# FFN-out's first two items take the last pair's chunks last; the beginning and the first pairs are reordered; the norm scale is made on ScalarE

### Which function is being tuned?

```
x += 0.5 * swiglu(rmsnorm(x)) @ w_out        # FFN 0, D_FF = 2816
x += token_mix(rmsnorm(x))                   # projection, short conv and pooling, projection
x += cross_attention(rmsnorm(x), K/V of rmsnorm(mem))
x += 0.5 * swiglu(rmsnorm(x)) @ w_out        # FFN 1
rmsnorm(x) = x * rsqrt(mean(x*x) + 1e-6) * gain
```

### Which lines change?

What it does:

- FFN-out: item 0 runs over all chunks but the last pair's two, then item 1 over the same, then item 0's and item 1's last two. Item 1 waits for its slot's last reader. In the last pair of a group (`ends`) ScalarE and VectorE finish the last results before the weight splits h+9 and h+10, and `last_result` is folded in.
- Norm scale: ScalarE reads the mean square from PSUM, takes the logarithm with bias EPS, and then the exponential of -0.5 times it. VectorE's `rms` is gone. The square root of the memory norm at the start and of the last norm stay.
- First pairs: ScalarE copies mid1 first, then the third form; the wait for the added squares stands before mid2; `rms` stands behind the copy of mid5. Squares of odd and even chunks go to other tiles (`sq_forms`) where forms are made. VectorE's split h+4 stands before the third form.
- Beginning: the first four forms and split 0 stand before the memory copies; the gains of layer 0 are copied before the x tiles; the squares and their sums move from before the first pair into it, behind the late forms and last values.
- Weight sums ahead of pairs: one each with items 3, 4, 5 and 6; before, one with item 4, two with 5, one with 6.

The core of the diff:

```diff
@@ scalar
-            def rms():
+            def rms(n):
 
                 c.take("item_ready")
+                act.wait_ge(S["counts_made"], PS + 1)
+                c.own()
+                nc.scalar.activation(two(rstd[:, :]), tok(slot_of(n)), ACT.Ln, bias=eps).then_inc(S["norm_log"], 1)
+                c.did("norm_log")
                 c.note("item_done")
-                c.take("recip_done")
                 c.own()
-                nc.scalar.activation(rstd[:, :], sqsum[:, :], ACT.Sqrt).then_inc(S["rstd_ready"], 1)
+                nc.scalar.activation(rstd[:, :], rstd[:, :], ACT.Exp, scale=-0.5).then_inc(S["rstd_ready"], 1)
...
             c.take("par_ready")
+            for k in range(4):
+                first_half(k, G_FFN[0])
+            split(0)
+            act.wait_ge(S["item_ready"], N_PRO)
             for i in range(2):
-                act.wait_ge(S["item_ready"], N_PRO)
...
             for k in range(4):
-                first_half(k, G_FFN[0])
-            split(0)
+                gained(k, G_FFN[0])
             for k in range(4):
                 second_half(k, G_FFN[0])
                 if k == 1:
                     split(1)
-            for m in range(KC):
-                if m == 2:
-                    split(2)
-                if m >= 3:
-                    act.wait_ge(S["sq_added"], m - 2)
-                square(m)
-                if m == 2:
-                    for k in range(4):
-                        difference(k, G_FFN[0])
-                    split(3)
+            split(2)
+            for k in range(4):
+                difference(k, G_FFN[0])
+            split(3)
...
-            def pair(l, w, i, A, C, h, first):
-
-                if first:
-                    third_form()
+            def pair(l, w, i, A, C, h, first, ends):
+
                 c.take("prod_ready")
-                if first:
-                    act.wait_ge(S["sq_added"], 7 * (4 * l + 3 * w + 1))
                 middle(mid1, A, 1)
                 split(h + 4)
                 if first:
+                    third_form()
                     late_forms(G_FFN[w])
+                if first and l + w == 0:
+                    for m in range(KC):
+                        if m >= 3:
+                            act.wait_ge(S["sq_added"], m - 2)
+                        square(m, True)
...
                 split(h + 6)
+                if first:
+                    act.wait_ge(S["sq_added"], 7 * (4 * l + 3 * w + 1))
                 middle(mid2, A, 3)
-                if first:
-                    rms()
                 c.take("prod_ready")
                 middle(mid5, C, 2)
+                if first:
+                    rms(I_FFN[w])
                 silu(mid1)
...
-                split(h + 9)
-                result_hi(mid2, 2 * i, 1)
-                c.take("prod_ready")
-                split(h + 10)
+                if ends:
+                    result_hi(mid2, 2 * i, 1)
+                    c.take("prod_ready")
+                    silu(last_res)
+                    split(h + 9)
+                    result_hi(last_res, 2 * i + 1, 0)
+                    split(h + 10)
+                else:
+                    split(h + 9)
...
@@ vector
-            def split_sums(h):
+            def split_sums(h, m):
 
                 split(h)
-                strassen, at = weights_at(h)[0:2]
-                if strassen and at < 3:
-                    weight_sums(h, *((0,), (1, 2), (3,))[at])
+                if 3 <= m < 7:
+                    weight_sums(h + 4 - m, m - 3)
...
-            def rms(n):
-
-                s = step("item_done")
-                nc.vector.tensor_scalar(two(sqsum[:, :]), tok(slot_of(n)), EPS, None, ALU.add).then_inc(s, 1)
-                s = step("recip_done")
-                nc.vector.reciprocal(sqsum[:, :], sqsum[:, :]).then_inc(s, 1)
...
             for k in range(4):
                 first_half(k, G_FFN[0])
             split(0)
+            weight_sums(0, 0, 1, 2)
+            dve.wait_ge(S["mem_copied"], 2)
...
-            weight_sums(0, 0, 1, 2)
             split(2)
...
                 if first:
+                    split(h + 4)
                     third_form()
-                    split(h + 4)
                     late_forms(G_FFN[w])
                     last_values(G_FFN[w])
+                if first and n == 0:
+                    for m in range(KC):
+                        add_square(m, True)
                 combine(mid1, B, STEPS * n + 2, 3 * n + 1)
...
+                if ends:
+                    result_lo(mid5, 2 * i + 1, 1)
+                    last_normed(A, both)
+                    result_lo(mid2, 2 * i, 1)
+                    last_gated(A, both)
+                    split(h + 9)
+                    result_lo(last_res, 2 * i + 1, 0)
+                    split(h + 10)
...
@@ tensor
+                    def part(m, q0, q1):
+                        for q in range(q0, q1):
+                            pe.wait_ge(S["hid_ready"], hid + 4 * (q // 2) + 3 + q % 2)
+                            last = three_passes([bank(slot_of(n + m), b, 0, HT) for b in range(2)], q, k,
+                                                lambda a, o: w_half(a, h + m)[:, q, :],
+                                                lambda a, o: H[:, a, q, o * HT:(o + 1) * HT])
+                        return last
...
-                    for m in range(KC):
-                        token_item(n + m, h + m, H, k, hidden_ready if m == 0 else None, m >= 4)
+                    c.take("w_ready")
+                    part(0, 0, k - 2)
+                    pe.wait_ge(S["psum_read"], 3 * pairs_done[0] - (2 if g < 2 else 0))
+                    c.take("w_ready")
+                    part(1, 0, k - 2)
+                    for m in range(2):
+                        part(m, k - 2, k).then_inc(S["item_ready"], 1)
+                        c.note("item_ready")
+                    for m in range(2, KC):
+                        token_item(n + m, h + m, H, k, None, m >= 4)
```

More of the change, by code:

```diff
@@ L420, in _ @@
                 nc.gpsimd.memset(invc[:, t:t + 1], 1.0 / (t + 1)).then_inc(S["counts_made"], 1)
+            nc.gpsimd.memset(eps, EPS).then_inc(S["counts_made"], 1)
             pool.wait_ge(S["mem_rstd"], 1)
@@ L489, in hi_part, with square @@
                 c.did("xn_hi")
-            def square(m):
+            def square(m, forms=False):
                 c.own()
-                nc.scalar.activation(sqsum[:, :] if m == 0 else sq[m % 2], xT[:, m, :], ACT.Square)\
+                nc.scalar.activation(sqsum[:, :] if m == 0 else (sq_forms if forms else sq)[m % 2], xT[:, m, :], ACT.Square)\
                     .then_inc(S["x_sq"], 1)
@@ L527, in forms_of @@
                     first_half(m, gcol)
+                    gained(m, gcol)
                     difference(m, gcol)
@@ L707, in ffn @@
                     for i in range(0, k // 2):
-                        pair(l, w, i, A[i % 2], C, h, g == 0 and i == 0)
+                        pair(l, w, i, A[i % 2], C, h, g == 0 and i == 0, 2 * i + 2 == k)
                         h += STEPS
-                    last_result(k // 2 - 1)
                     for m in range(KC):
@@ L724, in _ @@
             for l in range(0, DEPTH):
-                c.take("par_ready")
+                if l:
+                    c.take("par_ready")
                 ffn(l, 0)
@@ L929, in add_square @@
                     s = step("sq_added")
-                    TT(sqsum[:, :], sqsum[:, :], sq[m % 2], ALU.add).then_inc(s, 1)
+                    TT(sqsum[:, :], sqsum[:, :], (sq_forms if forms else sq)[m % 2], ALU.add).then_inc(s, 1)
             def form_lo(f, k, in_, scale):
@@ L1040, in _, with layer_gains @@
             nc.vector.tensor_copy(par[:, :], bank(0, 0, 0, N_PAR)).then_inc(s, 1)
-            s = step("par_ready")
-            nc.vector.tensor_copy(parl[:, 0:KC], par[:, 0:KC]).then_inc(s, 1)
+            def layer_gains(l):
+                s = step()
+                nc.vector.tensor_copy(parl[:, 0:G_MIX], par[:, ds(l * 2 * KC, 3 * KC)]).then_inc(s, 1)
+                for g, r in zip((G_MIX, G_ATT, G_MEM), range(R_GAINS, R_PSCALE, 2 * KC)):
+                    s = step()
+                    nc.vector.tensor_copy(parl[:, g:g + KC], par[:, ds(l * KC + r, KC)]).then_inc(s, 1)
+                s = step()
+                nc.vector.tensor_copy(parl[:, G_PSCALE:G_CONV], par[:, ds(l * 4 + R_PSCALE, 4)]).then_inc(s, 1)
+                s = step("par_ready")
+                nc.vector.tensor_copy(parl[:, G_CONV:], par[:, ds(l * 12 + R_CONV, 12)]).then_inc(s, 1)
+            layer_gains(0)
             for t in range(5):
@@ L1131, in last_gated, with pair @@
                     gated_up(last_res, bank(A, 1, 0, HT), -1.0)
-            def pair(w, i, A, B, C, h, first, both):
+            def pair(w, i, A, B, C, h, first, both, ends):
                 n = pairs_done[0]
@@ L1211, in ffn @@
                     for i in range(0, k // 2):
```

(3 more changed lines are left out.)

79 lines of the change are left out of this document (36 added, 43 removed).

### What did one profiled run look like?

The page is one execution under the profiler, slowest core; times in us unless marked ns, Lnnn a source line. Parts: engine busy times, 40 slices in busy tenths (PEclk is TensorE's granted clock), DMA queues, the critical chain, the costliest instruction groups (busy, mean ns, idle before and its releaser), DMA issues.

```text
span 2788.1 us, 43389 instructions
## 1 busy us (share of the span) xinstructions
PE 2588.9 (93%) x17691; PEld 2531.6 (91%) x17691; DVE 1873.2 (67%) x2299; ACT 1114.6 (40%) x1482; POOL 57.2 (2%) x115
## 2 busy tenths in 40 slices
PE   3999999999996999999979999999999888999998
PEld 3999999999984999999979999999999678999997
DVE  5867767765562786766788585767555548858585
ACT  5533434323353453443545252442234535525252
POOL 1000000010000000000000000001100000000000
PEclk7999999999999999999989999999999999999999
DMA  2222313222247122131213222232124451322221
GB/s 99 76 91 61 103 52 97 76 65 77 83 131 255 46 76 91 61 106 61 76 46 97 71 80 87 72 103 65 62 76 140 150 177 49 102 65 76 76 83 69
DMA packets 212936, 246.26 MB, mean 88 GB/s; under 512 B 7318, under 2 KB 201586, under 8 KB 212738
## 3 DMA queue, kind: packets, MB, share of 16 engines
q1 hardware_dynamic: 206688, 234.38, 26.1%
q0 software_dynamic: 3728, 5.35, 0.6%
q10 hardware_dynamic: 2322, 3.77, 0.4%
HBM read 236.02 MB, written 7.44 MB: 87 GB/s over the span
## 4 chain that ended last, share of the span: by engine, by line
PE 71%; DVE 19%; ACT 5%; DMA 2%; issue 2%; DVEq 0%; ACTq 0%; SPq 0%
PE psum L1549 40%; PE psum L1640 29%; DVE W L897 6%; PE psum L1585 2%; ACT W L481 1%; DVE H L1109 1%; DVE F L1087 1%; DVE raw L908 1%; DMA raw<-in_cache_mem_k 1%; DVE F L1102 1%; DVE F L1094 1%; DMA raw<-in_cache_mem_v 1%; ACT XF L499 1%; DVE sqsum L1019 1%; ACT H L565 1%
## 5 line engine op out<-in xcount | busy, mean ns | idle before, releaser
L1640 PE MATMUL psum<-XF,W 128*128 128x320 f32 x7392 | 1107.9, 312 | 80.2 <-ACT F L623 59.7
L1640 PEld LDWEIGHTS psum<-XF,W 128*128 128x128 f32 x7392 | 1099.9, 190 | 86.2 <-ACT F L623 63.0
L1549 PE MATMUL psum<-H,W 128*128 128x320 f32 x5760 | 868.4, 313 | 38.1 <-DVE H L1109 33.1
L1549 PEld LDWEIGHTS psum<-H,W 128*128 128x128 f32 x5760 | 858.3, 190 | 47.3 <-DVE H L1109 40.0
L481 ACT ACTIVATE W<-raw 128x1024 fp32r<-128x1024 f32 x472 | 500.8, 1061 | 503.1 <-DVE F L1024 359.3
L897 DVE TENSOR_TENSOR W<-raw,W 128x1024 fp32r<-128x1024 f32 x472 | 578.5, 1226 | 104.8 <-ACT W L481 72.5
L1549 PE MATMUL psum<-XF,W 128*128 128x320 f32 x2304 | 346.2, 312 | 9.7 <-DVE F L1307 9.7
L1549 PEld LDWEIGHTS psum<-XF,W 128*128 128x128 f32 x2304 | 341.5, 189 | 11.1 <-DVE F L1307 10.3
L1024 DVE TENSOR_TENSOR F<-psum,rstd 128x640 f32<-128x640 f32 x104 | 85.8, 825 | 255.7 <-PE psum L1549 252.2
L565 ACT ACTIVATE H<-F 128x320 fp32r<-128x320 f32 (+1 forms) x192 | 94.9, 494 | 317.4 <-DVE F L1102 173.1
L630 ACT ACTIVATE F<-F 128x320 f32<-128x320 f32 x176 | 83.1, 472 | 214.4 <-DVE F L1096 75.5
(11 more groups left out here) (141 smaller groups left out, 1384.6 us busy)
## 6 DMA issues: line engine op xcount, KB each, us to landing
raw<-in_ffn_w_in SPq DMA_DIRECT2D x176, 512.0 KB, 4.7
raw<-in_ffn_w_out SPq DMA_DIRECT2D x32, 1024.0 KB, 5.1
raw<-in_mix_w_in SPq DMA_DIRECT2D x16, 1024.0 KB, 5.4
raw<-in_xattn_wkv SPq DMA_DIRECT2D x16, 1024.0 KB, 5.4
raw<-in_cache_mem_k SPq DMA_DIRECT2D x16, 1024.0 KB, 5.1
raw<-in_cache_mem_v SPq DMA_DIRECT2D x16, 1024.0 KB, 4.9
raw<-in_ffn_w_out SPq DMA_DIRECT2D x16, 768.0 KB, 4.4
raw<-in_mix_w_out SPq DMA_DIRECT2D x8, 1024.0 KB, 5.0
```

Source lines behind the costliest of these rows:

```text
L1549: last = mm(out, lhs(a, o), rhs(b, o), start=(k == 0 and n == 0), stop=(k == K - 1 and n == 2))
L1640: last = mm(bank(out, e, 0, HT), w_half(a, h)[:, e * 4 + k, :], form(FORMS[s])[:, b, k, :], start=(start and k == 0 and n == 0), stop=(k = ...
```

### How long did it take before?

| | us |
|---|---|
| median of three runs | 2788.4 |
| lowest, highest | 2787.73, 2788.44 |
| the profiled execution | 2789.88 |
| its span, first to last instruction | 2788.1 |
| TensorE busy | 2588.9 (93%) |
| VectorE busy | 1873.2 (67%) |
| ScalarE busy | 1114.6 (40%) |

### What was predicted before the run?

TensorE, busy 93% of the span, was taken as the bound; 24.6 + 20.5 + 10.4 + 7.3 + 6.6 + 7.5 = 76.9 us off the profiled 2789.9 gave 2713.0, 2711.5 as median; forecast 2712, range 2703 to 2724.

### What happened to the run time?

New time over old: 0.9741, so faster.

| | before | after |
|---|---|---|
| median | 2788.4 | 2715.3 (four runs, 2714.5 to 2720.6) |
| profiled execution, span | 2789.9, 2788.1 | 2714.5, 2712.7 |
| ratio after/before | | 0.9741, 95% interval 0.9724 to 0.9758 |

The medians are 73.1 us apart and the two profiled executions 75.4. The forecast was a median of 2712 and 76.9 us profile to profile. So the stages gave 1.5 us less than forecast.

A forecast was written before the change was run, and what follows sets the result against it.

The forecast's parts named there:

- Ends of groups: Twelve FFN-out starts: TensorE's waits for last results vanish, gaining 24.6 us at eight chunks and 20.5 at three with six.
- the second rival: FFN-out with six chunks: cover too thin, fourth result 1 to 3 us late, clock falls; 2724; chance 0.13.
- Beginning: Start through the first pair: TensorE starts at 22.0, second pair's product 1 at 86.0 instead of 96.4; gain 10.4 us.
- Norm scale: FFN first pairs: mid5's copy goes first, two table loads and two functions take 4.1 us; product 5 directly follows product 4.
- The rival with one load: Norm scale: one table load serves both functions, 1.28 us off product 6 in four starts, 5.1 us; 2707; chance 0.12.
- Second FFN of layer 0: Its first pairs: second pair's product 1 at 989.7 instead of 996.9; gain 7.3 us.
- Layer 1's: Layer 1's second FFN, with a 4.68 us gap in the same place as layer 0's; gain 6.6 us.
- First FFN of layer 1 with its group end: Layer 1's entry: VectorE shrinks the end's gain to 2.3 us; product at 1451.3 instead of 1458.8; gain 7.5, end included.
- Elsewhere: Mix and attention: the norm scale is hidden and ScalarE has room for some 20 us more work; gain 0.
- The other rivals: Product 3 and combine later, 2722, chance 0.10; VectorE gives waits back, 2757, 0.05; interleaved items slower, 2839, 0.03.
- the slower case: FFN-out: interleaving two accumulating items makes 1056 matmuls run at 0.27 us, costing 127 us; 2839; chance 0.03.
- The signs of being wrong: Wrong if the second pair's second product starts elsewhere than near 86, 990 and 1451, or if low-clock stretches stay.

The follow-up runs named there:

- e1_ends_undone: Changed kernel with both group-end parts undone: TensorE's first two FFN-out items whole, ScalarE and VectorE in the old order; 2764.4 us, 49.1 above it.
- e2_items_cut_only: Changed kernel with TensorE's items still cut, but ScalarE and VectorE again queue the last pair's work behind FFN-out's first splits and copies; 2722.4 us.
- e5_scale_before_copy: Changed kernel with the norm scale by Ln and Exp formed ahead of the copy of mid5, not behind it; 2712.2 us.
- e11_norm_later: Changed kernel with TensorE summing the squares behind product 3 in the very first pair, not ahead of it; 2716.2 us.
- e12_old_beginning: Changed kernel with the beginning in the old order: forms and memory copies in turn with weight sums, squares and adds ahead of the first pair; 2720.8 us.
- e4_sqrt: Changed kernel with the norm scale again by VectorE's reciprocal and ScalarE's square root, in the new place; 2731.0 us.
- e8_one_table: Changed kernel with an explicit load, before each logarithm, of the one table holding both logarithm and exponential; 2711.7 us.
- e8_one_table_early: Changed kernel with the table of both functions loaded ahead of ScalarE's last form in first pairs, and ahead of Ln in the mix; 2706.6 us.
- e13_best: Changed kernel with e8_one_table_early and e11_norm_later together; 2705.7 us, 0.9706 of the kernel before.
- e3_queue_order_only: Changed kernel with TensorE's first two FFN-out items whole again, ScalarE and VectorE keeping the new order; four executions of 2877 to 7209 us.

### Why was the prediction right, and where it was short?

By its own steps, profile to profile:

- **Ends of groups**, forecast 24.6 and 20.5; the table has 24.61 and 20.49, and e1_ends_undone 24.3 and 20.2. Shown. The cover at k = 6 (six chunks) held with 0.40 us, so the second rival (fourth result late) did not come; e2_items_cut_only shows what it would have been without the reordering, 1.25 us of wait an end.
- **Beginning**, forecast 10.4, measured 9.2: the second pair's product 1 at 87.31, not 86.0. TensorE began at 22.18 (22.0) and the gap before product 2 ended at 47.45 (47.1). The failed term is the chain from the adds on: they ended 0.6 later (63.2, not 62.6), the sum of squares took 1.8 us and product 3 4.9 at low clock, so ScalarE got its middle at 70.26 instead of some 68.9. From there the chain took what was forecast. The step that I did not see is that the very copy that goes ahead of the scale waits here for TensorE: e5_scale_before_copy and e11_norm_later remove this in two ways and get 2.7 and 3.6 us, counted from their first product. Nor did I see that order and scale overlap here (e12_old_beginning, e4_sqrt); it doesn't change the sum, only what one may call the cause.
- **Norm scale.** Two loads, 0.80 and 0.74: 4.14 us against the 4.1 forecast. The rival with one load did not come; e8_one_table gives its price, 3.5 us by medians. By stages it is 3.8 in the three later groups and 0.9 at the start counted from the first product, 4.7, where I had 5.1. Second FFN of layer 0: forecast 7.3, measured 6.8 (product 6 at 958.80, where it would have been 981.3 less the 22.87 by which this stage began earlier, 958.4, and then 1.23 us of wait, 967.34 against 966.8). Layer 1's: 6.15 for 6.6. Of the 0.5 us by which l0F1 came late, 0.4 were there when VectorE's combine began (957.92, forecast 957.5), and its cadence behind that was 9.4 us, not the 9.25 that I copied from the old pair. Product 5 does come directly behind product 4, as forecast, but the place of the copy that brings it there is worth nothing: with the scale ahead of the copy (e5_scale_before_copy) these stages are as long, within 0.05. The prediction credited the new order and the new functions together; in these stages the gain is the functions', 4.1 of the 6.8 by e4_sqrt, and the place counts only with the old functions (1.8).
- **First FFN of layer 1 with its group end**: forecast 7.5, measured 6.33 + 0.85 = 7.2. That the end's gain shrinks was right; e1_ends_undone shows it, 5.97 at the end and 3.80 back.
- **Elsewhere**, forecast 0, measured 0.95 in mix and attention. The later kernels scatter by up to 5 us there with the same code, so this is no effect of the change that could be shown. That it brings the sum nearer to the forecast is luck; without it the stages give 74.4.
- 24.6 + 20.5 + 9.2 + 6.8 + 6.2 + 7.2 + 0.95 = 75.4. No term was right by two errors that cancel; every one but the ends came out a little short. The other rivals: no interleaved item is slower (56.3 us for 384 matmuls), so the slower case did not come. VectorE didn't give it back: apart from layer 1's entry, which the forecast had counted, the later stages kept what the ends gave.
- **The signs of being wrong.** The second product of the second pair starts at 87.3, 967.3 and 1416.8. The prediction gave the last two by the old trace's time; with the 22.9 and 34.9 us that the trace had gained ahead of these stages they are 990.2 and 1451.7, against 990 and 1451. The other sign, that low-clock stretches stay, did come: behind the waits of 4.67, 9.00 and 10.50 us at the start and of 5.97 us in layer 1's first FFN the granted clock was 0.50. The prediction's own account had low clock at those at the start ("at low clock", "low clock again"), so this sign was worded too widely and does not speak against the account.

### What carries over to other kernels?

Where a consumer needs a late producer's data last, reorder the consumer's own work first: here cutting two items gave 40 us, and the new order of the producers' queues 6 more, and only where the cover was 3.5 us. Two edits that shorten the same wait don't add, and a single one of them undone says too little about either; run both crossings. Where an in-order engine makes a scale, look at what stands ahead of it in its queue in each place where the code runs: a copy that did not wait in three places waited 3.7 us in the fourth.

### What did the runs show of the hardware that was not expected?

- After the same wait of 3.03 us in front of the same product, TensorE's clock fell in one run and not in another. Windows of six us from there, in e8_one_table_early and then in e13_best (columns as above, the granted clock third from the end):

```profile
949.00:955.00 6.00, 6.00 (x24) 6.00 (x25) 3.75 (x5) 5.34 (x7) 0.00 (x0) 0.51 0.52 157
```

```profile
948.00:954.00 6.00, 5.94 (x40) 5.94 (x41) 4.86 (x6) 5.47 (x8) 0.00 (x0) 1.00 0.48 143
```

  0.51 is the lower level (1.2 GHz), 1.00 the upper (2.4 GHz). The low stretch cost that stage 2.3 us (-0.25 and -2.53 in the table). In l1F1, behind waits of 3.03 and 3.04 us, six us had a mean of 0.72 in e13_best and in e8_one_table: the first lost 1.1 us by it (-1.45 against -2.53), the second nothing (-1.25), since the wait of 1.23 us for a weight split that follows in its l0F1, at full clock, is gone in l1F1. At the start the clock was at 0.50 behind each of the first four waits of the changed kernel, e4_sqrt, e5_scale_before_copy and e11_norm_later; these were 4.17 to 10.53 us long. So the price of a 3 us wait can be given from these runs only as a range, 0 to 2.3 us.
- A change of ScalarE's function table cost 1.28 us and nothing beyond it that these runs show; two of them could be saved or hidden with the same functions in the same order.
- One kernel (e3_queue_order_only) ran all its executions at a lowered mean clock, with TensorE busy 97% of the span in the profiled one, on a chip where the kernel before did not. No run here explains it.
